# Decoder layer on eight cores: moved state tiles, joined first transfers, chunk sums by a small product

### What does this kernel compute?

```python
mod = jax.nn.silu(c) @ w_ada + b_ada                    # six groups: sh1, sc1, gt1, sh2, sc2, gt2
h = _rmsnorm(x, g1n) * (1 + sc1) + sh1
z = h @ w_in                                            # xc, bg, cg, q, k, v, o, gates, ga, gb
hm, C1, n1, m1 = _mlstm_chunkwise(q, k, v, i_pre, logf, C0, n0, m0)
merged = sigmoid(ga) * conv_branch + sigmoid(gb) * sigmoid(o) * rmsnorm(hm)
x = x + gt1 * (merged @ w_out)
h = _rmsnorm(x, g2n) * (1 + sc2) + sh2
x = x + gt2 * (jnp.square(jax.nn.relu(h @ w_up)) @ w_down)
y = _rmsnorm(x, g_final)                                # also returned: conv state, C1, n1, m1
```

### What was edited?

1. The tiles CT and CN trade places with OG in the memory that the later tiles reuse, and the wait of UP 0's eviction for the state writes is gone.
2. The first transfers are joined: parameters, fold matrix and the first half of ada 0 in one, x and key weights of slice 0 in another; the identity goes to the later pack. The x slices lie in reverse order, so that x slice 0 borders on key slice 0.
3. The four partial sums are folded by a product of AROW with two columns of the fold matrix, where a transpose and a reduction stood; A1 comes in one VectorE operation per slice from a precomputed B1 = (1 + b) * g.
4. Key slice 0 is multiplied by kind: hi-hi for all seven blocks, then hi-lo, then lo-hi; its first two x blocks are split first (xta). Two warm-up products fewer are issued (warm 6 for warm 8).
5. In UP 0 the sum for the norm (sums) comes four products later.

```diff
...
-    ev = [("warm", 10), ("ada", 0), ("turned", 0), ("warm", 8), ("xt", 0), ("wk", 0), ("xt", 1), ("kmm", 0, 0), ("ada0b", 0), ("kmm", 0, 1),
+    ev = [("warm", 10), ("ada", 0), ("turned", 0), ("warm", 6), ("xta", 0), ("wk", 0), ("xt", 0), ("xt", 1), ("kmm", 0, 0), ("ada0b", 0), ("kmm", 0, 1),
           ("turned0b", 0), ("wk", 1), ("kmm", 0, 2), ("ada", 1), ("kmm", 1, 0), ("xt", 2), ("turned", 1), ("wk", 2), ("kmm", 1, 1), ("kmm", 1, 2),
           ("wk", 3), ("xt", 3),
           ("kmm", 2, 0), ("kmm", 2, 1), ("ada", 2), ("kmm", 2, 2), ("turned", 2), ("wk", 4), ("xt", 4), ("ownx", 0), ("kmm", 3, 0), ("kmm", 3, 1),
...
-for name, width_ in (("ident", P), ("params", 112), ("tris", 3 * P), ("masks", 65), ("n0", H), ("w_gate", KT * 2 * H), ("conv0", 2 * KT), ("m0", 1),
-                     ("bg_rows", 2 * H), ("bg_cols", 2), ("fold", 2 * H)):
+for name, width_ in (("ident", P), ("tris", 3 * P), ("masks", 65), ("n0", H), ("w_gate", KT * 2 * H), ("conv0", 2 * KT), ("m0", 1),
+                     ("bg_rows", 2 * H), ("bg_cols", 2), ("params", 112), ("fold", 2 * H)):
...
-PACK1 = PACK_AT["params"].stop
+PACK2 = PACK_AT["params"].start
+PACK1 = PACKN - PACK2
+LEAD = -PACKN % 16
...
-    ada0_d, x_turned0_d, wk0_d = din("w_ada0", [2, P, KT, P]), din("x_turned0", [2, P, NPRI * P]), din("w_k0", [2, P, H * DK])
+    ada0_d, ada0b_d = din("pack1_ada0", [P, PACK1 + KT * P]), din("w_ada0b", [P, KT, P])
+    xw0_d, x_turned1_d, wk1_d = din("x_turned0_w_k0", [P, NPRI * P + H * DK]), din("x_turned1", [P, NPRI * P]), din("w_k1", [P, H * DK])
     x_turned_d = din("x_turned", [3, P, 2, NPRI * P])
     wk_d = din("w_k", [3, P, 2, H * DK])
     c_d = din("c", [P, KT, 2])
     c_rows_d = din("c_rows", [P, 2, D])
-    pack1_d, pack_d = din("pack1", [P, PACK1]), din("pack", [P, PACKN - PACK1])
...
-    RAW = sb("RAW", [P, RAWN, 2, KT, P])
-    PACK = sb("PACK", [P, PACKN])
+    PR = sb("PR", [P, LEAD + PACKN + RAWN * 2 * KT * P])
+    PACK = PR[:, LEAD:LEAD + PACKN]
+    RAW = PR[:, LEAD + PACKN:].rearrange("p (s t k n) -> p s t k n", s=RAWN, t=2, k=KT)
...
-    XTR = sb("XTR", [P, KT, NPRI * P], scope=scope)
+    XW = sb("XW", [P, KT * (NPRI * P + H * DK)], scope=scope)
     scope.close()
+    XTW = KT * NPRI * P
+    XTR = XW[:, 0:XTW].rearrange("p (k n) -> p k n", k=KT)
+    WKR = XW[:, XTW:].rearrange("p (k n) -> p k n", k=KT)
+
+    def xtr(k):
+
+        return XTR[:, KT - 1 - k, :]
...
-    CT = sb("CT", [P, H, DV + 1], scope=ml)
+    OG = sb("OG", [P, KT, N], scope=ml)
     VF = sb("VF", [P, KT, N], scope=ml)
     KWO = sb("KWO", [P, H, DK], scope=ml)
     VT = sb("VT", [P, H, DV + 1], scope=ml)
-    CN = sb("CN", [P, H, DV + 1], scope=ml)
     SQJ = sb("SQJ", [P, DV], scope=ml)
     HN = sb("HN", [P, H + 1, DV], scope=ml)
     HMS = sb("HMS", [P, KT, NS], scope=ml)
-    OG = sb("OG", [P, KT, N], scope=ml)
+    CT = sb("CT", [P, H, DV + 1], scope=ml)
+    CN = sb("CN", [P, H, DV + 1], scope=ml)
...
@@ -455,11 +465,11 @@
 
         @block.sync
         def _(sp):
-            sp.dma_start(PACK[:, 0:PACK1], pack1_d).then_inc(S("pack_in"), 16)
-            for t in range(2):
-                sp.dma_start(RAW[:, 0, t], ada0_d[t]).then_inc(S("ada0_in") if t == 0 else raw_in[0], 16)
-                sp.dma_start(XTR[:, t, :], x_turned0_d[t]).then_inc(xt_in[t], 16)
-                sp.dma_start(WKR[:, t, :], wk0_d[t]).then_inc(wk_in[t], 16)
+            sp.dma_start(PR[:, LEAD + PACK2:LEAD + PACKN + KT * P], ada0_d).then_inc(S("ada0_in"), 16)
+            sp.dma_start(XW[:, XTW - NPRI * P:XTW + H * DK], xw0_d).then_inc(S("xw0_in"), 16)
+            sp.dma_start(RAW[:, 0, 1], ada0b_d).then_inc(raw_in[0], 16)
+            sp.dma_start(xtr(1), x_turned1_d).then_inc(xt_in[1], 16)
+            sp.dma_start(WKR[:, 1, :], wk1_d).then_inc(wk_in[1], 16)
...
-                pool.wait_ge(S("scale_done"), 5)
...
             def turned(a):
+
                 if a == 0:
-                    pe.wait_ge(S("pack_in"), 16)
                     pe.wait_ge(S("arow_done"), 1)
                 else:
                     pe.wait_ge(S("arow_done"), ada_rows(a))
                     pe.wait_ge(S("mod_done"), ada_rows(a) - 1)
                 for x in range(2 if a else 1):
-                    ins = turn(mod_ps(a)[:, x * P:(x + 1) * P], AROW[:, x * P:(x + 1) * P])
+                    ins = mm(mod_ps(a)[:, 2 * x:2 * x + 2], AROW[:, x * P:(x + 1) * P], FOLD[:, 0:2], start=True, stop=True)
                 ins.then_inc(S("turn_mm"), 1)
 
             def turned0b(_):
                 pe.wait_ge(S("arow_done"), 2)
-                turn(mod_ps(0)[:, P:2 * P], AROW[:, P:2 * P]).then_inc(S("turn_mm"), 1)
+                mm(mod_ps(0)[:, 2:4], AROW[:, P:2 * P], FOLD[:, 0:2], start=True, stop=True).then_inc(S("turn_mm"), 1)
 
             def kmm(k, part):
 
                 s = k % XR
+                if k == 0:
+                    if part == 0:
+                        pe.wait_ge(S("xt0_hi"), 1)
+                        pe.wait_ge(S("wk_hi"), 1)
+                    else:
+                        pe.wait_ge(S("wk_lo" if part == 1 else "xt_lo"), 1)
+                    for j in range(NPRI):
+                        rows = slice(j * P, (j + 1) * P)
+                        if part == 0 and j == 2:
+                            pe.wait_ge(S("xt_hi"), 1)
+                        ins = mm(heads(PS[:, KBANK[j], :]), (XTL if part == 2 else XTH)[:, 0, rows], heads((WKL if part == 1 else WKH)[:, 0]), start=part == 0, stop=False)
+                    if part == 2:
+                        ins.then_inc(S("k_mm"), 1)
+                    return
                 if part == 0:
                     pe.wait_ge(S("xt_hi"), k + 1)
                     pe.wait_ge(S("wk_hi"), k + 1)
                 for j in (range(2), range(2, 5), range(5, NPRI))[part]:
                     out, rows = heads(PS[:, KBANK[j], :]), slice(j * P, (j + 1) * P)
-                    mm(out, XTH[:, s, rows], heads(WKH[:, s]), start=k == 0, stop=False)
+                    mm(out, XTH[:, s, rows], heads(WKH[:, s]), start=False, stop=False)
...
                 for t in range(2):
-                    if t == 1 and (kind, i) == ("UP", 0):
-                        sums(0)
                     for k in range(KT):
+                        if t == 1 and (kind, i, k) == ("UP", 0, 4):
+                            sums(0)
...
@@ -915,17 +938,26 @@
             act.wait_ge(S("c_in"), 16)
             f(SIG[:], CC[:], ACT.Sigmoid).then_inc(S("sig_c"), 1)
 
+            def xta(_):
+
+                act.wait_ge(S("xw0_in"), 16)
+                f(XTH[:, 0, 0:2 * P], xtr(0)[:, 0:2 * P], ACT.Copy).then_inc(S("xt0_hi"), 1)
+
             def xt(k):
 
+                if k == 0:
+                    f(XTH[:, 0, 2 * P:NPRI * P], xtr(0)[:, 2 * P:NPRI * P], ACT.Copy).then_inc(S("xt_hi"), 1)
+                    return
                 act.wait_ge(xt_in[pair_in(k)], 16)
                 if k >= XR:
                     act.wait_ge(S("k_mm"), k - XR + 1)
-                f(XTH[:, k % XR], XTR[:, k, :], ACT.Copy).then_inc(S("xt_hi"), 1)
+                f(XTH[:, k % XR], xtr(k), ACT.Copy).then_inc(S("xt_hi"), 1)
 
             def wk(k):
 
-                act.wait_ge(wk_in[pair_in(k)], 16)
-                act.wait_ge(S("scale_done"), pair_in(k) + 1)
+                if k:
+                    act.wait_ge(wk_in[pair_in(k)], 16)
+                act.wait_ge(S("mod_done"), pair_in(k) + 1)
                 if k >= XR:
                     act.wait_ge(S("k_mm"), k - XR + 1)
                 f(WKH[:, k % XR], WKR[:, k, :], ACT.Copy, scale=A1[:, k, 0:1]).then_inc(S("wk_hi"), 1)
...
-                act.wait_ge(S("scale_done"), 5)
...
             def turned(a):
 
-                pieces = 2
                 m = ADA_ORDER[a // 4] + 2 * (a % 4)
                 if a == 0:
-                    modulation(SC1, 1, mod_ps(0)[:, 0:P], 1, True)
+                    dve.wait_ge(S("ada0_in"), 16)
+                    own.link(stt(B1[:], BADA[:, SC1:SC1 + KT], 1.0, G1, ALU.add, ALU.mult))
+                    modulation(SC1, 1, mod_ps(0)[:, 0:2], 1)
                 else:
-                    modulation(m, pieces, mod_ps(a), ada_rows(a), ADA_ORDER[a // 4] in (SC1, SC2))
+                    modulation(m, 2, mod_ps(a)[:, 0:4], ada_rows(a))
 
             def turned0b(_):
-                modulation(SC1 + 1, 1, mod_ps(0)[:, P:2 * P], 2, True)
-
-            def modulation(m, pieces, src, unit, is_scale):
+                modulation(SC1 + 1, 1, mod_ps(0)[:, 2:4], 2)
+
+            def modulation(m, pieces, src, unit):
                 dve.wait_ge(S("turn_mm"), unit)
-                dve.wait_ge(S("pack_in"), 16)
-                own.link(dve.tensor_reduce(MOD[:, m:m + pieces, :], src.rearrange("p (x g c) -> p x c g", x=pieces, g=4)[:, :, 0:2, :],
-                                           AX.X, ALU.add))
-                tt(MOD[:, m:m + pieces, :], MOD[:, m:m + pieces, :], bc(BADA[:, m:m + pieces], 2), ALU.add).then_inc(S("mod_done"), 1)
```

(47 more changed lines are left out.)

### What does the profiler show before the change?

How to read it: one execution, slowest core, us unless ns; L and a number is a source line. 1 busy time by engine, 2 the same in 40 slices (tenths; PEclk the granted TensorE clock), 3 DMA queues, 4 the chain that set the end, 5 groups by cost and what they waited for, 6 DMA issues and landing times.

```text
span 432.1 us, 7934 instructions; the slowest of 8 cores (403.6 to 432.1 us)
## 1 busy us (share of the span) xinstructions
PE 414.7 (96%) x2994; PEld 381.3 (88%) x2994; DVE 207.1 (48%) x493; ACT 111.8 (26%) x264; POOL 36.8 (9%) x48
## 2 busy tenths in 40 slices
PE   6999999999999999999999999999779999999994
PEld 5777668998998988999999899999779999999993
DVE  1336536872568677549702477554341775000013
ACT  3325338648422220021012434213011110000001
POOL 1000000000000000029911000320000000000000
PEclk8999999988888888888888999999969999999998
DMA  7999999996225763757958649999999999999901
GB/s 186 322 322 316 331 320 330 331 337 218 97 99 180 215 221 137 212 206 214 322 195 253 195 162 294 318 261 280 186 340 333 311 298 347 340 337 334 332 8 50
DMA packets 18230, 109.01 MB, mean 252 GB/s; under 512 B 2176, under 2 KB 3344, under 8 KB 6672
## 3 DMA queue, kind: packets, MB, share of 16 engines
q1 hardware_dynamic: 17312, 106.36, 77.1%
q0 software_dynamic: 736, 2.13, 1.6%
q10 hardware_dynamic: 144, 0.01, 0.0%
HBM read 106.89 MB, written 1.61 MB: 251 GB/s over the span
## 4 chain that ended last, share of the span: by engine, by line
PE 83%; DMA 8%; DVE 3%; issue 2%; ACT 1%; SPq 1%; DVEq 0%; POOL 0%; ACTq 0%; POOLq 0%
PE PS L895 54%; DMA sm<-SMO 5%; PE PS L768 4%; PE PS L732 3%; PE PS L734 3%; PE PS L733 3%; DMA XTR<-x_turned 3%; PE PS L657 2%; PE PS L663 2%; PE PS L660 2%; PE PS L593 1%; PE PS L631 1%; PE PS L677 1%; PE PS L721 0%; PE PS L720 0%
## 5 line engine op out<-in xcount | busy, mean ns | idle before, releaser
L895 PEld LDWEIGHTS PS<-HF,RAW 128*128 128x128 f32 x1376 | 175.7, 208 | 8.4 <-issue 7.3
L895 PE MATMUL PS<-HF,RAW 128*128 128x132 f32 (+1 forms) x1376 | 177.0, 295 | 6.1 <-DVE TL L1543 5.5
L1238 DVE SCALAR_TENSOR_TENSOR JUNK<-RAW,SILU 128x1024 f32<-128x1024 f32 x64 | 85.0, 1327 | 5.4 <-DVE JUNK L1238 1.5
L895 PE MATMUL PS<-U,RAW 128*128 128x132 f32 x512 | 57.8, 276 | 0.0
L895 PEld LDWEIGHTS PS<-U,RAW 128*128 128x128 f32 x512 | 57.7, 190 | 0.0
L1508 DVE SCALAR_TENSOR_TENSOR X<-PS,MOD,X 128x128 f32<-128x128 f32 (+1 forms) x32 | 7.0, 280 | 58.3 <-PE PS L895 58.3
L1020 ACT ACTIVATE XPH<-XP,RSX 128x128 fp32r<-128x128 f32 x56 | 17.2, 389 | 32.6 <-PE PS L734 32.5
L732 PE MATMUL PS<-KHI,XPH 128*128 128x512 f32 x56 | 25.0, 446 | 0.0
L734 PE MATMUL PS<-KHI,XPL 128*128 128x512 f32 x56 | 24.3, 433 | 0.0
L733 PE MATMUL PS<-KLO,XPH 128*128 128x512 f32 x56 | 24.3, 433 | 0.0
L657 PE MATMUL PS<-WKH,XTH 128*128 128x512 f32 x56 | 23.7, 423 | 0.0
(11 more groups left out here) (306 smaller groups left out, 427.0 us busy)
## 6 DMA issues: line engine op xcount, KB each, us to landing
RAW<-w_ada_rows SPq DMA_DIRECT2D x16, 1024.0 KB, 10.5
RAW<-w_up SPq DMA_DIRECT2D x16, 1024.0 KB, 14.7
RAW<-w_down SPq DMA_DIRECT2D x16, 1024.0 KB, 18.4
RAW<-w_ada SPq DMA_DIRECT2D x7, 1024.0 KB, 18.4
RAW<-w_xc SPq DMA_DIRECT2D x4, 1024.0 KB, 22.5
RAW<-w_cg SPq DMA_DIRECT2D x4, 1024.0 KB, 13.8
RAW<-w_bg SPq DMA_DIRECT2D x4, 1024.0 KB, 7.8
RAW<-w_v SPq DMA_DIRECT2D x4, 1024.0 KB, 8.2
```

Of the source, the lines that this page charges most:

```text
L895: ins = mm(out[:, t], weights(kind, i, t, k), x(k), start=first and k == 0, stop=last and k == KT - 1)
L1238: ins = stt(JUNK[:], raw_rows(slot)[:, t], 0.5, SILU[:, q], ALU.mult, ALU.mult, accum_out=MOD[:, m, q:q + 1])
```

### How long did it take before?

| what | value |
|---|---|
| median of 3 runs | 434.69 us (434.49 to 453.36) |
| the profiled execution's own time | 433.66 us |
| its span, slowest core (core 0) | 432.1 us |
| spans of cores 0 to 7 | 432.1, 430.3, 408.5, 403.9, 406.3, 403.6, 406.2, 407.8 us |
| mean granted clock of cores 0 to 7 | 0.914, 0.918, 0.989, 0.987, 0.989, 0.993, 0.990, 0.983 |
| PE busy | 414.7 us (96%) |
| DVE busy, ACT busy | 207.1 us (48%), 111.8 us (26%) |
| DMA | 109.01 MB, mean 252 GB/s |
| chain of waits, by engine | PE 83%, DMA 8%, DVE 3%, issue 2% |
| in that chain, `DMA sm<-SMO` | 4.9% of the span |
| in that chain, `DMA XTR<-x_turned` | 3.4% of the span |

### What happened to the run time?

Run time went down by 5.0%.

The changed kernel takes 413.56 us (median of 6 runs, 411.97 to 452.37), the kernel before 434.73 us in the same series (433.26 to 453.36). The ratio of the fast runs is 0.950, interval 0.947 to 0.954, but the fast runs of the kernel before, 433 to 435 us, are of the kind of its profile, where two cores stand at a granted clock of 0.81 for a long middle part. Of the eight executions of the changed kernel whose cores are on record, two of them outside the six, three had such cores (433.79, 452.37 and 452.06 us). So the ratio mostly compares clocks and not work. In a later series on another chip the two kernels could be compared with the clock full on all cores: 408.0 and 408.6 us before, 408.8 to 410.5 us (median 409.7) changed.

What follows compares the result with a forecast made beforehand. The prediction took TensorE to bound the kernel nearly everywhere. Its terms, 8.5 us for the removed wait, minus 1 for weights, plus 2 in the opening, gave 9.5 us, from 434.7 to 425.2; predicted 425.0 us, range 419.5 to 429.5.

Steps and rivals of the forecast that it cites:

- everything else is TensorE work that stays: Rest of the kernel: outside the up projection wait and the opening, TensorE's work was to stay, with no gain counted.
- The removed wait: Behind the first three up projections: TensorE's 5.5 us wait goes; with the half clock after it, worth 8.5 us.
- About 1 us comes back as a wait for weights: Up projection: state writes still share the DMA engines with its weights, so about 1 us returns as waiting.
- The clock after the gap: After the up projection gap, 316 to 322 us: clock at 0.50 loses about 3.0 us, counted as gained back.
- The opening: Start of the kernel: earlier first key product and cheaper modulation transposes, taken as 2 us together.
- the first key product about 1 us earlier: Opening: splitting two of seven x blocks first takes 0.27 us for 0.95, and products by kind wait less; about 1 us.
- its slow side: Opening and up projection: late joined transfer idles TensorE, clock halves, weights still wait; about 438 us; slower by over 2% 0.03.
- products with two columns take a third of a transpose: Later modulation units: two transposes of together 0.38 us fall to a third; over seven units about 1.5 us of TensorE.

### Why was the prediction wrong?

The forecast was 425.0 us (425.2 by its sum): 8.5 us from a removed wait in the up projection, 1 us back for weights and 2 us in the opening, with everything else kept. The time measured was 413.56 us against 434.73.

**The main cause of the measured difference is TensorE's granted clock, not the work that the change removes.** In the profile of the kernel before, cores 0 and 1 stand at 0.81 from about 82 to 240 us and end at 432.1 and 430.3 us; the other six stand at 1.00 and end at 403.6 to 408.5 us. In the changed kernel's profile all eight stand at 1.00 there and end at 402.2 to 410.6 us. Run again side by side on one chip, with all clocks full, the kernel before took 408.0 and 408.6 us and the changed one 408.8 to 410.5 us; and one run of the changed kernel in which cores 2 and 3 had the low clock took 433.8 us, just what the kernel before took with cores 0 and 1 so (433.7 us). At equal clocks the change is worth nothing or costs about 1 us: on that one chip the cores at full clock span 403.9 us in the mean before, 403.1 us with the tile move alone and 404.8 us with the whole change. The step that failed first is "everything else is TensorE work that stays": the work stayed, its clock did not. The table of the kernel before shows the spans of its eight cores 28 us apart, and the prediction did not ask whether the metric's core would remain one with the low clock. That it had the direction right is luck: the work that it counted did not bring the gain.

**The removed wait: right in mechanism, wrong in worth.** TensorE's wait behind the third up projection (1.7 to 6.6 us, mean 5.1, on the six cores at full clock) is gone, as forecast. "About 1 us comes back as a wait for weights" is the term that was mis-sized: 5.0 us came back in the mean, 6.1 us on the slowest core, with a piece of reduced clock (0.66 over 5 us). With the tile move alone in the kernel before, waits for the up projection's weights of 3.0 to 6.5 us appeared. With the tile move alone taken out of the changed kernel, waits of 2.3 to 5.5 us for the state writes were back on the cores at full clock, and these cores span 404.4 to 409.3 us, no longer than before. From the first product of the up projection to the end the cores at full clock took 132.6 us in the mean, before and after. TensorE was started 5 us earlier into a stretch that the transfers set. From 285 to 335 us the slowest core's DMA engines are 96% busy at 316 GB/s. Sixteen 1 MB units of up weights pass through the same eight buffers as four 1 MB units of modulation rows, for which TensorE has no product. One unit takes TensorE 3.7 us and the transfers 3.3 us at that rate, so as an estimate the twenty units take 66 us to land where TensorE needs 60 us. With 1 MB of state writes left out the time fell by 1.9 us (2.9 us in the mean of the cores) and the waits by 1.2 us in the mean, which shows the transfers as a limit, and not the state writes as the whole of it.

**The clock after the gap was counted as if it were bound to the gap.** The 3 us that the half clock costs on core 0 behind the wait for the state writes were added to the gain. With the wait put back into the changed kernel, the half clock came with it on two of four cores (0.50 up to about 296 us), and these cores still ended no later. So both were part of time that the transfers would have taken anyway.

**The opening: 2 us forecast, 0.7 us lost.** Against the same product, the sum for the norm comes 0.7 us later in the mean. Three steps failed. First, "the first key product about 1 us earlier": it starts at 11.5 us in the mean, 11.3 before. The product waits for the split of x, and the split of two of seven blocks takes 0.42 us, where the forecast had 0.27. It also waits for one joined transfer of x and key weights where x came alone, and starts at 9.6 us in the mean for 8.9 before, which is more than the shorter split saves. That the joined transfer lands later was named in the prediction, for its slow side, and left out of the sum.

Second, c, the 8 KB input of the modulation, was not in the sum at all. It and the joined transfer of parameters and first weights land late on half of the cores, whose first modulation product starts at 8.3 to 8.6 us where the latest stood at 7.98; the gap of up to 2.8 us is followed by a clock of 0.50, on two of these cores until about 14 us. With c sent first the latest start was 7.79 us, with the joined transfer of parameters as the new last wait; the latest sum came only 0.3 us earlier and the mean not at all. The Trainium skill, "DMA: Bandwidth & Descriptors", section "Issuing engines are not separate DMA queues", says that transfers issued from different engines run on the same 16 DMA engines and interleave. The trace agrees: c left the ScalarE queue at 1.05 to 1.06 us in both kernels, and ScalarE could use it at 3.5 to 4.6 us before and at 5.4 to 8.0 us in the changed kernel.

Third, "products with two columns take a third of a transpose". These are the lines of the two, before on core 2 and after on core 5, 14 to 66 us:

```profile
L593 PE MATMUL PS<-PACK,AROW 128*128 128x128 f32 x15 | 2.9, 271 | 0.0
...
L593 PEld LDWEIGHTS PS<-PACK,AROW 128*128 128x128 f32 x15 | 2.1, 140 | 1.0
```

```profile
L651 PEld LDWEIGHTS PS<-PR,AROW 128*128 128x128 f32 x28 | 4.2, 190 | 0.6
L651 PE MATMUL PS<-PR,AROW 128*128 128x2 f32 x28 | 3.5, 230 | 0.0
...
L656 PEld LDWEIGHTS PS<-PR,AROW 128*128 128x128 f32 x2 | 0.4, 190 | 0.1
...
L656 PE MATMUL PS<-PR,AROW 128*128 128x2 f32 x2 | 0.3, 210 | 0.0
```

Each of the fifteen products with two columns comes as two passes, each with its own weight load of 190 ns. Together they take 3.8 us of products and 4.6 us of weight loads, where the fifteen transposes took 2.9 and 2.1 us and 1.5 us of TensorE were to be saved. What the change does save is VectorE's reduction. How much of the 0.7 us each of the three costs is not shown.

**What stays open** is why the low clock is rarer with the changed kernel. With the change whole, cores with it were met in 3 of 8 and in 0 of 6 runs, and in 2 of 4 with c sent first and 0 of 4 with the state writes cut; with the kernel before in 6 of 6 (by their times), 9 of 11 and 11 of 11; with the tile move alone in 6 of 6, with the opening alone in 6 of 6, and with the change whole but key slice 0 by blocks in 3 of 6. These are few runs on several chips, and the whole change was never run on the chip of the last two. They say that neither half of the change does it alone, and do not say what does. If the change does make the low clock rarer, that is its whole worth, the 21 us of the medians; no run here tests how.

### What carries over to other kernels?

Before a gain is added up, compare the cores of the profile with each other: where the metric's core differs by 6% from others that run the same program, and its granted clock stands at 0.81, the sum is worked out for a clock that may not be there in the next run, and both kernels are to be compared at equal clocks. A wait that stands in front of a stretch in which the DMA engines are full is a rest in which they catch up; taking it away pays only as far as the buffers are ahead, and here that was close to nothing of 5 us. Joining two transfers makes whatever needs the first of them wait for both (here the split of x began 0.6 us later for it). A narrow product is not a cheap product: its weight load is the price, and in float32 it was paid twice.

### What did the runs show of the hardware?

- The granted clock has a level of 0.81 besides 1.00 (2.4 GHz) and 0.50 (1.2 GHz). In the profiles it came at 77 to 90 us, in dense products, lasted to between 235 and 250 us and cost about 24 us of 408. With the tile move taken out of the changed kernel cores 2 and 3 had it from about 303 us to the end instead, and spanned 427.6 and 423.8 us. Executions near 450 us have cores with a mean clock of 0.86; none of them was traced.
- The low clock comes in pairs of cores. In all 62 executions of these series whose cores are on record, cores 0 and 1, 2 and 3, 4 and 5, 6 and 7 had it together or not at all (a mean clock below 0.96), and one pair of a die often had it without the other.
- Two gaps of nearly one length can end differently: in the kernel before, a gap of 2.22 us in the opening of core 7 left a clock of 0.55 to 0.60 from 8 to 12 us, and one of 1.93 us on core 2 left it at 1.00.
- The same stationary operand, AROW in float32, cost 190 ns per weight load in a product and 140 ns in a transpose.
